# First norm: weights applied in natural layout, parts taken from the transposes, idle transposes on TensorE

**Profiler page.** How to read it: one execution, slowest core, us unless ns; L and a number is a source line. 1 busy time by engine, 2 the same in 40 slices (tenths; PEclk the granted TensorE clock), 3 DMA queues, 4 the chain that set the end, 5 groups by cost and what they waited for, 6 DMA issues and landing times.

```text
span 1500.7 us, 20181 instructions
## 1 busy us (share of the span) xinstructions
PE 1395.2 (93%) x7773; PEld 1166.6 (78%) x7774; DVE 745.7 (50%) x811; ACT 657.8 (44%) x949; POOL 208.9 (14%) x271
## 2 busy tenths in 40 slices
PE   5999999899988888999999998997999999999991
PEld 4789998688954445999988768996888888888870
DVE  6545405712045554325710532367666666886762
ACT  6223314311157665105521531243566565776553
POOL 2000012000034341000000000001132111343220
PEclk9999999999999999999999999998999999999995
DMA  4111100120000005023311010167697777998877
GB/s 149 57 56 48 37 29 1 44 69 28 29 1 1 1 0 197 29 85 113 113 43 42 3 43 29 71 249 259 236 349 225 232 228 224 344 368 298 267 233 252
DMA packets 92955, 190.64 MB, mean 127 GB/s; under 512 B 3980, under 2 KB 38920, under 8 KB 92888
## 3 DMA queue, kind: packets, MB, share of 16 engines
q1 hardware_dynamic: 85336, 163.10, 30.4%
q0 software_dynamic: 7552, 26.60, 7.1%
HBM read 163.99 MB, written 25.69 MB: 126 GB/s over the span
## 4 chain that ended last, share of the span: by engine, by line
PE 78%; DVE 6%; DMA 5%; issue 5%; ACT 4%; POOL 1%; SPq 0%; DVEq 0%; POOLq 0%; ACTq 0%
PE psum L1604 15%; PE psum L1605 14%; PE psum L1606 14%; PE psum L1946 5%; PE psum L1948 5%; PE psum L1947 5%; DMA expert_raw_b<-in_w_e 3%; PE psum L1962 2%; PE psum L1960 2%; PE psum L1961 2%; PE psum L1856 2%; PE psum L1786 2%; PE psum L1834 1%; PE psum L1787 1%; PE psum L1591 1%
## 5 line engine op out<-in xcount | busy, mean ns | idle before, releaser
L1604 PE MATMUL psum<-w_split,act_split 128*128 128x256 f32 x896 | 256.3, 286 | 9.4 <-DVE act_split L1312 5.0
L1605 PE MATMUL psum<-w_split,act_split 128*128 128x256 f32 x896 | 254.9, 284 | 0.0
L1606 PE MATMUL psum<-w_split,act_split 128*128 128x256 f32 x896 | 254.9, 284 | 0.0
L1604 PEld LDWEIGHTS psum<-w_split,act_split 128*128 128x128 f32 x896 | 173.5, 194 | 10.8 <-DVE act_split L1312 5.9
L1605 PEld LDWEIGHTS psum<-w_split,act_split 128*128 128x128 f32 x896 | 173.6, 194 | 0.3 <-issue 0.2
L1606 PEld LDWEIGHTS psum<-w_split,act_split 128*128 128x128 f32 x896 | 173.4, 194 | 0.0
L1604 PE MATMUL psum<-act_split,w_split 128*128 128x512 f32 x384 | 151.1, 393 | 9.3 <-DVE w_split L1053 9.3
L1946 PE MATMUL psum<-act_split,xT_split 128*128 128x512 f32 x384 | 152.6, 398 | 2.4 <-DVE xT_split L1514 2.2
L1606 PE MATMUL psum<-act_split,w_split 128*128 128x512 f32 x384 | 150.9, 393 | 0.0
L1605 PE MATMUL psum<-act_split,w_split 128*128 128x512 f32 x384 | 150.8, 393 | 0.0
L1948 PE MATMUL psum<-act_split,xT_split 128*128 128x512 f32 x384 | 150.4, 392 | 0.0
(11 more groups left out here) (326 smaller groups left out, 2527.1 us busy)
## 6 DMA issues: line engine op xcount, KB each, us to landing
expert_raw_b<-in_w_e SPq DMA_DIRECT2D x64, 1024.0 KB, 8.4
expert_raw_a<-in_w_e SPq DMA_DIRECT2D x32, 1024.0 KB, 6.4
arena<-in_w_in SPq DMA_DIRECT2D x14, 1024.0 KB, 5.1
arena<-in_x SPq DMA_DIRECT2D x16, 512.0 KB, 6.6
arena<-in_w_out SPq DMA_DIRECT2D x4, 1024.0 KB, 5.1
arena<-in_w_mk SPq DMA_DIRECT2D x4, 1024.0 KB, 5.2
arena<-in_w_mv SPq DMA_DIRECT2D x4, 1024.0 KB, 5.1
arena<-in_w_mq SPq DMA_DIRECT2D x4, 1024.0 KB, 5.1
```

The costliest lines, as they stand in the source:

```text
L1604: te.matmul(o, lhs(0, k), rhs(0, k), start=(k == 0), stop=False)
L1605: te.matmul(o, lhs(0, k), rhs(1, k), start=False, stop=False)
L1606: last = te.matmul(o, lhs(1, k), rhs(0, k), start=False, stop=(k == n - 1))
```

**Old kernel.**

| what | value |
|---|---|
| time, median of 3 (lowest to highest) | 1503.87 us (1502.44 to 1504.01) |
| profiled execution: its time, its span | 1502.68 us, 1500.7 us |
| busy share: TensorE, its weight load, VectorE, ScalarE | 93%, 78%, 50%, 44% |
| granted TensorE clock over the span | 0.977 |
| one tile of the first norm to the next (L1077 at 12.93 and 16.18 us) | 3.26 us |
| ScalarE per tile, mean: square, read of its sum, Ln, Exp, two high parts | 1.045 + 0.186 + 0.294 + 0.203 + 2 x 0.628 = 2.98 us |
| transfers from 10 to 15 us | 343 GB/s |
| last of the small vectors landed, first TensorE operation | 7.42 us, 7.46 us |
| TensorE busy from 50 to 100 us | 50 of 50 us |

**Reference program.**

```python
def rmsnorm(x, g):
    x32 = x.astype(jnp.float32)
    y = x32 * lax.rsqrt(jnp.mean(x32 * x32, axis=-1, keepdims=True) + EPS)
    return y.astype(x.dtype) * g

def parallel_mixer(h, w_in, ...):
    proj = h @ w_in            # 1024 x 1024 times 1024 x 3592
    ...

def reference(x, mem, ln_mix, w_in, ...):
    h = rmsnorm(x, ln_mix[l])
    x = x + parallel_mixer(h, w_in[l], ...)
    ...                        # cross-attention, mixture of experts, final norm
```

**Change tried.** The norm's weights are loaded once more, as `gmix`, repeated on all 128 partitions (512 KB, between the loads of the first two tiles). VectorE multiplies a tile by its reciprocal root and by the weights in one operation, ahead of the transposes. ScalarE and VectorE then take the high and low parts straight from the PSUM banks. ScalarE takes a tile's high part one tile later instead of two, and splits the first weights one tile earlier. TensorE's transposes wait for the low parts of the tile two before. Ahead of the transposes of tiles 1 to 5 TensorE does 12 transposes of the identity into an unused bank.

```diff
+        gmix = view(RP + 36 * KB, D)
...
             for i in range(NT):
                 sp.dma_start(xs[:, i, :], x_d[i]).then_inc(x_in[i], 16)
+                if i == 0:
+                    sp.dma_start(gmix, t["ln_mix"].broadcast_to([P, D])).then_inc(gmix_in, 16)
...
             act.wait_ge(const_made, 2)
-            for i in range(NT + 2):
+            for i in range(NT + 1):
                 if i < NT:
                     act.wait_ge(x_in[i], 16)
                     norm_rstd(i, xs, sq_mix)
-                if i >= 2:
-                    norm_hi(i - 2, i - 2, hS)
-                if i == 7:
+                if i >= 1:
+                    act.wait_ge(h_trans, i)
+                    for q in range(2):
+                        a(hS[0][:, HALF * q:HALF * (q + 1), (i - 1) * P:i * P],
+                          psum[:, 4 + 2 * ((i - 1) % 2) + q, :].rearrange("p (k s) -> p k s", k=HALF),
+                          ACT.Copy).then_inc(hi_part, 1)
+                if i == 6:
                     split_hi(0)
...
             for i in range(NT + 1):
                 if i < NT:
                     dve.wait_ge(x_in[i], 16)
-                    norm_scale(i, i, xs)
+                    dve.wait_ge(gmix_in, 16)
+                    if i >= 2:
+                        dve.wait_ge(h_trans, i - 1)
+                    dve.wait_ge(rs_done, i + 1)
+                    v.scalar_tensor_tensor(htmp[:, i % 2, :], xs[:, i, :], rstd[:, i:i + 1], gmix,
+                                           ALU.mult, ALU.mult).then_inc(h_made, 1)
...
                 if i:
-                    norm_parts(i - 1, i - 1, hS, G_MIX)
+                    for q in range(2):
+                        sl = (slice(None), slice(HALF * q, HALF * (q + 1)), slice((i - 1) * P, i * P))
+                        dve.wait_ge(hi_part, 2 * (i - 1) + q + 1)
+                        v.tensor_tensor(hS[1][sl], psum[:, 4 + 2 * ((i - 1) % 2) + q, :].rearrange("p (k s) -> p k s", k=HALF),
+                                        hS[0][sl].bitcast(F32), ALU.subtract).then_inc(hT_part, 1)
...
                 pe.wait_ge(h_made, j + 1)
-                if j >= JF + 2:
+                if j >= JF + 2 or 2 <= j < NT + 2:
                     pe.wait_ge(hT_part, 2 * (j - 1))
...
+            def keep_busy(n, bank=5):
+                for _ in range(n):
+                    te.transpose(psum[:, bank, 0:P], ident[:], ident[:])
+
             for i in range(NT):
+                if 0 < i < 6:
+                    keep_busy(12, 3)
                 norm_transposes(i, htmp[:, i % 2, :])
```

More of the change, by code:

```diff
@@ L245, in hybrid_layer @@
         x_in = [sem(f"x_in{i}") for i in range(NT)]
+        gmix_in = sem("gmix_in")
         mem_in = sem("mem_in")
@@ L711, in norm_hi @@
                 for q in range(2):
-                    act.wait_ge(scaled, 2 * j + q + 1)
+                    act.wait_ge(scaled, 2 * (j - NT) + q + 1)
                     a(dst[0][:, HALF * q:HALF * (q + 1), i * P:(i + 1) * P],
@@ L1585, in norm_transposes @@
                 pe.wait_ge(h_made, j + 1)
-                if j >= JF + 2:
+                if j >= JF + 2 or 2 <= j < NT + 2:
                     pe.wait_ge(hT_part, 2 * (j - 1))
                 elif j >= 2:
-                    pe.wait_ge(scaled, 2 * (j - 1))
+                    pe.wait_ge(scaled, 2 * (j - 1 - NT))
                 for k in range(KD):
@@ L1898, in _ @@
             last.then_inc(rt_pe, 1)
-            def keep_busy(n, bank=5):
-                for _ in range(n):
-                    te.transpose(psum[:, bank, 0:P], ident[:], ident[:])
             keep_busy(48)
```

**After the run.** Run time stayed within half a per cent, down by 0.26%.

The changed kernel takes 1500.01 us, median of 14 runs (1497.64 to 1503.59), beside 1504.03 us before (14 runs, 1502.44 to 1507.35). The ratio is 0.9974, 95% interval 0.9966 to 0.9981: 4.0 us less, with 2.9 to 5.1 us in the interval.

The account below looks back on a forecast made before the run. VectorE was taken to limit the first norm at 3.26 us a tile, then ScalarE at 2.98; only the first projection product's start moves the end. +0.9 - 1.8 - 0.7, some 1.5 us earlier: 1502.3 us, range 1499.0 to 1505.2.

Parts of the forecast that it names:

- within 0.2%: Whole kernel: time within 0.2% of the kernel before, chance 0.70, beside 0.24 for faster by over 0.2% and 0.06 for slower.
- The gate product runs at the upper clock level: Gate product on TensorE: clock already at the high level, 24 products take 5.5 us instead of 7.3, 1.8 us back.
- The multiplication falls out of the chain behind the gate product: Chain from the gate product to the first projection product: the multiplication by the weights (L1077) drops out, 0.7 us less.
- The gate product starts 0.9 us later: First norm: 512 KB more weights delay TensorE's first work about 1.5 us, tiles regain near 1 us; start near 27.5.
- The new pass costs 1.28 us: VectorE, first norm: one two-tensor pass of about 1.28 us replaces scaling and L1077, giving 2.65 us a tile.
- The wait ahead of the projections and their cold start stay: TensorE before the first projection: idle transposes stop before the gates, so the 4.1 us wait and the cold start remain.
- The strongest way to the other side: First norm: clock stays low under idle transposes, 4.3 us a tile, five tiles 21.5 us, kernel ends near 1510 us.

**Why the prediction was right in direction, and too small.**

The kernel became faster by 4.0 us (1504.03 to 1500.01 us, ratio 0.9974, interval 0.9966 to 0.9981), where 1.6 us were forecast and "within 0.2%" was called the likeliest outcome. The main cause is that the first projection product, behind which TensorE is solidly busy, starts earlier: at 37.30 us in place of 39.73. With both kernels ended behind the first two projections, the change was worth 2.97 us of time (154.68 against 151.71 us). The larger part of it comes from the idle transposes, behind which the gate product runs at TensorE's upper clock level: without them the ended kernel took 1.7 us more (153.42 us), and the whole kernel 1503.76 in place of 1501.23 us on the same chip. The smaller part, 1.3 us in the ended kernels, comes from the new order of the norm's work.

*The gate product runs at the upper clock level: right.* The prediction put 24 products at 5.5 in place of 7.3 us. In the traces the stretch fell from 7.14 to 5.61 us, 1.53 us. The first products in the kernel before last 0.63 us and the later ones 0.39; after the change 23 of the 24 last 0.39 or 0.40. With the idle transposes taken out the first projection product started at 38.71 in place of 37.30 us. In the ended kernels' traces the granted clock over 24 to 37 us was 0.75 of full in the old order and 0.97 in the new one. The Trainium skill, page "TensorE: Matmul & The Clock Gate", Part 1, says that the throttled clock is the default and that activity releases it; by that rule, the traces agree.

*What the prediction left out about it.* The idle transposes need the new order. Put into the old kernel alone they changed nothing that can be told (ratio 1.0009, interval 0.9996 to 1.0021): there TensorE stood 2.67 us between the last transposes and the gate product, the clock fell to its lower level, and the first seven gate products were slow again. In the changed kernel that wait is 1.05 us, and none was. No run changed this wait alone, so that its length decides is argued from the traces and not shown by itself.

*The multiplication falls out of the chain behind the gate product: right.* Said: 0.7 us. Measured: from the first part to the split of the weights 1.83 in place of 2.60 us, 0.77 us.

*The gate product starts 0.9 us later: wrong, and this is the step that failed.* It starts 0.15 us earlier (26.44 against 26.59). Its first half held: 512 KB more at the front delayed TensorE's first operation from 7.46 to 9.13 us, 1.67 us where 1.5 were said. What follows failed, as the starts of the low parts on VectorE show, from the first, third and fifth tile, before and then after the change:

```profile
11.05 1.29 DVE L1084 TENSOR_TENSOR act_split<-work,act_split 128x512 fp32r<-128x512 f32 x2
...
17.56 1.29 DVE L1084 TENSOR_TENSOR act_split<-work,act_split 128x512 fp32r<-128x512 f32 x2
...
24.29 1.29 DVE L1084 TENSOR_TENSOR act_split<-work,act_split 128x512 fp32r<-128x512 f32 x2 [0.32 <-ACT act_split L713]
```

```profile
11.96 1.29 DVE L1112 TENSOR_TENSOR act_split<-psum,act_split 128x512 fp32r<-128x512 f32 x2 [0.67 <-ACT act_split L729]
...
18.88 1.28 DVE L1112 TENSOR_TENSOR act_split<-psum,act_split 128x512 fp32r<-128x512 f32 x2
...
24.16 1.28 DVE L1112 TENSOR_TENSOR act_split<-psum,act_split 128x512 fp32r<-128x512 f32 x2
```

The fifth tile's low parts set the start of the gate product, 2.3 us behind them in both kernels. At the first tile the changed kernel is only 0.91 us late, not 1.67: the multiplication by the weights, which stood between a tile's transposes and its parts, is gone there too, 0.76 us. The prediction counted this saving behind the gate product alone, and this is the larger part of the error. Over the next two tiles, while the idle transposes start at the low clock, 0.41 us is lost; the forecast 0.9 us had about 0.4 for this. Over the last two the tiles follow after 2.57 and 2.71 us in place of 3.26 and 3.47: 1.45 us gained, where near 1 us was said from 3.0 to 3.1 us a tile, the sum of the mean durations of ScalarE's instructions, 2.98 us. Together: +1.67 - 0.76 + 0.41 - 1.45 = -0.13 us.

Two things make the sum of 2.98 us too large. ScalarE's instructions overlap: the two high parts of a tile take 593 ns each and 1.09 us together, and the pair that starts at 20.14 us would end at 21.23, but the next square starts at 21.11. And a high part read from PSUM takes 593 ns in place of 628 ns from SBUF, 0.07 us less a tile. Besides, ScalarE now splits the gate's weights (0.87 us) behind the fifth tile's high parts and no longer ahead of them. Before, VectorE waited 0.32 us for ScalarE at that tile, and the step to it took 3.47 and not 3.26 us. The Trainium skill, page "ScalarE: Activation LUTs", section "What ACT_TABLE_LOAD costs", states that ACTIVATEs behind each other overlap by about 93 ns; by that rule, the trace agrees, with 0.12 us between the pair and the square. With the wait for the small vectors moved behind the first tile, TensorE began its transposes 1.19 us earlier and the projections 0.41 us: about a third of the late start still reaches the end.

*The new pass costs 1.28 us: right* (1,284 ns). The Trainium skill, page "VectorE: DVE Perf Modes", section "The perf-mode tier table", has a float32 `tensor_tensor` in its 1x mode where a `tensor_scalar` reaches 2x. The rows go the same way, though the new pass is a `scalar_tensor_tensor`: 1,284 ns against 754 ns for the scaling that it replaces, both on 1,024 elements, 1.7 times as long and not twice.

*The wait ahead of the projections and their cold start stay: right.* The wait is 3.33 us (it was 4.10, the 0.77 us less being the multiplication), and seven to ten products behind it last 0.5 us or more, before and after.

*The strongest way to the other side*, a clock that stays low under the idle transposes and tiles of 4.3 us, didn't happen: only the first dozen (2.77 us, later 1.47) and part of the next transposes were slow.

What isn't settled: 3.0 us are shown at the front, 4.0 were measured over the whole kernel. The interval of the whole, 2.9 to 5.1 us, just holds 3.0, and the times of the ended kernels, five runs each, spread over 1.7 and 2.0 us, so there may be nothing left to explain. With half the bytes of the expert weights in both kernels the difference was 4.2 us, which speaks against waits for these weights as the source of the rest. Another possibility is TensorE's later low-clock stretches, which fall in different places in two traces of one kernel. That wasn't tested. The times of the single executions point to the old order's clock: of 54 executions of the kernel before, 26 had a mean granted clock of 0.969 to 0.973, and none of 40 of the changed kernel was below 0.975. On the chip with 33 of the 54, the 17 with the lower clock took 1506.99 us (median) and the other 16 took 1503.34, beside 1501.23 for the changed kernel, and the first trace of before is one with the higher clock (0.977). But on another chip the two groups took 1504.61 and 1504.47 us, and the record of the clock isn't complete (below), so this stays a lead. The span of the profiled execution didn't show the gain at all (1500.7 and 1501.0 us), as that execution lost 3.6 us late at a wait for expert weights and the low clock behind it.

**What to carry to other kernels.**

Time a chain on an engine from start to start of the same instruction, not by adding mean durations: here the sum was 0.3 to 0.4 us a tile too large. The kernel before gave the warning: VectorE's means added up to 3.5 us a tile while its tiles followed every 3.26 us. When an operation falls out of a chain, look for every place where it stood in the chain: here it was saved at the first tile as well as at the end, and missing that turned a small gain into a forecast loss at that step. Idle work that is to keep TensorE's clock up depends on what lies between it and the products that it is meant for: here it was worth 1.7 us with a wait of 1.05 us there, and nothing with one of 2.67 us. Look for that wait first, and shorten it together with adding the idle work. With a change of a few us in 1,500, compare places in the traces and end the kernel early for timing; two spans of single executions can hide all of it.

**What the runs showed of the hardware that was not expected.**

- A wait of 2.67 us on TensorE, with steady work before it, was followed by the lower clock level in the one trace that had it; waits of 1.05 us and less, in five traces, were not. In between it isn't clear-cut. The ended kernel before had these two tiles' transposes, the first behind a wait of 2.06 us and still at the upper level (1.09 us), the second behind 2.16 us and at the lower one (1.97 us):

```profile
12.59 1.09 PE L1598 MATMUL psum<-ident,work 128*128 128x128 f32 x8 [2.06 <-DVE work L1075]
15.84 1.97 PE L1598 MATMUL psum<-ident,work 128*128 128x128 f32 x8 [2.16 <-DVE work L1075]
```

- How many of the 24 gate products ran slow in the old order varied between executions of the same work: 8, 9 and 10, that is 7.14, 7.37 and 7.66 us for the stretch. The changed order with its idle transposes showed none in five traces, so the gain from the clock is itself variable.
- The granted clock in the first trace of before reads 1.00 from 20 to 30 us although its gate products last 0.63 us; the durations show the lower level there, and the record doesn't. Eight transposes of a tile last 1.97 us in that trace, where the record reads 1.00, and 1.97 us in the ended kernel's, where it reads 0.50. The durations are the safer reading.
